# Zero-padded rotary operands, a router folded into the output projection, a down product by halves and a spread from row numbers, in a two-layer decoder trunk

### Which function is being tuned?

```python
def mla_attention(...):            # 8 heads, 128 columns without and 64 with rotation
    sc = (einsum("bqhd,bkhd->bhqk", qn, k_nope)
          + einsum("bqhr,bkr->bhqk", qr, k_rope)) * MLA_SCALE
    pr = softmax(where(k_pos <= q_pos, sc, -inf))
    return einsum("bhqk,bkhd->bqhd", pr, v) @ w_o

def moe_swiglu(x, w_router, b_router, w_gate, w_up, w_down):
    logits = x @ w_router + b_router
    top_val, top_idx = lax.top_k(logits, TOP_K)
    gates = scatter(softmax(top_val), top_idx)
    for e in range(N_EXPERTS):
        out += gates[..., e:e + 1] * swiglu(x, w_gate[e], w_up[e], w_down[e])

h = layer_norm(DN_ALPHA * h + mix, ...)
h = layer_norm(DN_ALPHA * h + ffn, ...)
```

### What does the change do?

The rotary parts of queries and keys, 64 rows, are filled up with zeros to 128 rows (POOL writes the zeros), and the scores' second product takes all 128 rows. The output projection finishes tile 0 first; tile 0's transposes and router product are issued between the projection's products of tile 1. The router has the tokens on the output rows, with both parts of its weights side by side, in place of a product with the experts on the rows that was turned back. The first expert's rows are split as soon as half of them is gathered. `moe_acc` is written after these rows' low parts. In each item's last down product the first 512 columns are finished before the second 512. The last item's spread is built from row numbers instead of transposed picks, its output is copied, spread, added and counted by halves of the columns. At seven places PE runs products whose result nobody reads (`idle_products`). The declarations of tiles and semaphores are left out.

```diff
@@ -127,7 +127,8 @@
         conv_wb = sb("conv_wb", [P, NM, 5])
         gains = sb("gains", [P, MX + 2 + 3])
         rows = sb("rows", [P, 3 * NH + NE + HR])
-        wrt_hi, wrt_lo = sb("wrt_hi", [P, KD, NE], F32R), sb("wrt_lo", [P, KD, NE], F32R)
+        wrt = sb("wrt", [P, KD, 2 * NE], F32R)
+        wrt_hi, wrt_lo = wrt[:, :, 0:NE], wrt[:, :, NE:2 * NE]
         pos_i = sb("pos_i", [P, NT], I32)
         dt_bias, a_log, d_skip = (rows[:, k * NH:(k + 1) * NH] for k in range(3))
         b_rt = rows[:, 3 * NH:3 * NH + NE]
...
@@ -481,7 +481,14 @@
 
             pool.wait_ge(cumT_ready, 1)
             g.dma_start(cum_rows, dt_T[0:NT * NH, 0:P]).then_inc(cum_out, 16)
-            with pool.Fori(0, NJ - NT) as j:
+            with pool.Fori(0, 2 * NG + NT) as j:
+                pool.wait_ge(pow_go, j + 1)
+                inverse_root(j)
+            pool.wait_ge(ln_done, 2 * NT)
+            g.memset(qr_T[ROPE:P, :, :], 0.0).then_inc(rope_pad, 1)
+            g.memset(kr_T[ROPE:P, :], 0.0).then_inc(rope_pad, 1)
+            pool.wait_ge(rope_pad, 2)
+            with pool.Fori(2 * NG + NT, NJ - NT) as j:
                 pool.wait_ge(pow_go, j + 1)
                 inverse_root(j)
 
...
@@ -544,6 +551,11 @@
 
             def tok(t):
                 return slice(t * P, (t + 1) * P)
+
+            def idle_products(bank, n):
+
+                for _ in range(n):
+                    mm(ps[:, bank, 0:2 * P], tri[:], causal_add[:], start=True, stop=True)
 
             def three(outp, a, b, first, last):
 
...
@@ -779,6 +791,7 @@
                 if s == len(steps) - NT:
                     last.then_inc(tile0_mm, 1)
 
+            idle_products(4, 9)
             to_channel_major(0, 0)
             for j in range(GU):
                 gate_up(0, j)
...
@@ -824,6 +837,7 @@
             latents(1, range(NPART, KD))
 
             for t in range(NT):
+                idle_products(7, 3 - t)
                 pe.wait_ge(kq_done, t + 1)
                 for j in range(2):
                     tr(ps[:, 4 + 2 * t, j * P:(j + 1) * P], ckv_n[:, t, j * P:(j + 1) * P], ident[:])
...
@@ -832,6 +846,7 @@
                     last = tr(ps[:, 5 + 2 * t, j * P:(j + 1) * P], q_n[:, t, j * P:(j + 1) * P], ident[:])
                 last.then_inc(kq_tr, 1)
 
+            idle_products(3, 3)
             pe.wait_ge(kqT_done, NT)
             for u in range(9):
                 pe.wait_ge(*full(R_KVB + u))
...
@@ -879,7 +894,7 @@
                     pe.wait_ge(v1_done, a - 1)
                 nk = (t + 1) * P
                 mm(ps[:, SCORE_BANKS[a % 4], 0:nk], qn_T[:, h, tok(t)], kn_T[:, h, 0:nk], start=True, stop=False)
-                mm(ps[:, SCORE_BANKS[a % 4], 0:nk], qr_T[0:ROPE, h, tok(t)], kr_T[0:ROPE, 0:nk], start=False, stop=True)\
+                mm(ps[:, SCORE_BANKS[a % 4], 0:nk], qr_T[:, h, tok(t)], kr_T[:, 0:nk], start=False, stop=True)\
                     .then_inc(sc_mm, 1)
 
             def weighted_values(a):
...
@@ -891,6 +906,7 @@
                                               for j in range(t + 1)]).then_inc(o_mm, 1)
 
             pe.wait_ge(qrT_done, NT)
+            pe.wait_ge(rope_pad, 2)
             for a in range(4):
                 scores(a)
             pe.wait_ge(v_done, 1)
...
@@ -907,7 +923,8 @@
             weighted_values(NA - 1)
 
             pe.wait_ge(o_done, NA)
-            for h, t in tile_by_tile(0, AH):
+            def mixer_rows(h, t):
+
                 if t == 0:
                     pe.wait_ge(*full(R_O + h))
                 for f in range(2):
...
@@ -917,17 +934,34 @@
                     last.then_inc(direct_used, 1)
                 elif h == AH - 1:
                     last.then_inc(tile0_mm, 1)
-            for t in range(NT):
-                to_channel_major(t, 2)
-
-            turned(4, NE, (wrt_hi, wrt_lo), hT_done, 6 * NT - 1, 4).then_inc(rt_mmT, 1)
-            pe.wait_ge(rt_T_ready, 1)
-            turn_back(4, NE, logits_T).then_inc(rt_mm, 1)
-
+
+            def router(t):
+
+                for k in range(KD):
+                    if k % 4 == 0:
+                        pe.wait_ge(hT_done, 2 * (2 * NT + t) + k // 4 + 1)
+                    mm(ps[:, 4 + t, 0:2 * NE], h_hi[:, k, tok(t)], wrt[:, k, :], start=(k == 0), stop=False)
+                    last = mm(ps[:, 4 + t, 0:NE], h_lo[:, k, tok(t)], wrt_hi[:, k, :], start=False, stop=(k == KD - 1))
+                last.then_inc(rt_mm, 1)
+
+            for h in range(AH):
+                mixer_rows(h, 0)
+            for h in range(4):
+                mixer_rows(h, 1)
+            to_channel_major(0, 2)
+            mixer_rows(4, 1)
+            mixer_rows(5, 1)
+            router(0)
+            mixer_rows(6, 1)
+            mixer_rows(7, 1)
+            idle_products(3, 9)
+            to_channel_major(1, 2)
+            router(1)
+            idle_products(6, 3)
             pe.wait_ge(chosen_done, 1)
-            mm(ps[:, 5, 0:NE], stri[:], chosen[:, 0, :], start=True, stop=True)
-            group(ps[:, 5, NE:2 * NE], [(stri[:], chosen[:, 1, :]), (ones[:], chosen[:, 0, :])])
-            mm(ps[:, 5, 2 * NE:3 * NE], ones[:], chosen_sum[:], start=True, stop=True).then_inc(pos_mm, 1)
+            mm(ps[:, 5, 2 * NE:4 * NE], stri[:], chosen[:].rearrange("p t e -> p (t e)"), start=True, stop=True)
+            mm(ps[:, 5, 4 * NE:6 * NE], ones[:], chosen[:].rearrange("p t e -> p (t e)"), start=True, stop=True)\
+                .then_inc(pos_mm, 1)
 
             def gather(i):
 
...
@@ -935,6 +969,8 @@
                 for k in range(KD):
                     last = group(ps[:, 2 + k // 4, (k % 4) * P:(k % 4 + 1) * P],
                                  [(h_tok[:, t, k * P:(k + 1) * P], pick[:, t, :]) for t in range(NT)])
+                    if k == 3:
+                        last.then_inc(gat_half, 1)
                 last.then_inc(m_gat, 1)
 
             def next_rows(i):
...
@@ -1008,16 +1045,22 @@
                 pe.wait_ge(x_e_ready, i + 1)
                 next_rows(i)
                 down_moe(NC - 2, (1,))
-                down_moe(NC - 1)
-
-            pe.wait_ge(last_pick, NT)
-            for t in range(NT):
-                last = tr(ps[:, 4, t * P:(t + 1) * P], pick[:, t, :], ident[:])
-            last.then_inc(last_tr, 1)
+                pe.wait_ge(m_hT, i * NC + NC)
+                for f in range(2):
+                    for j in range(DN):
+                        r = AT["dn", NC - 1, j]
+                        split_moe(r)
+                        last = three(ps[:, f, :], (hid_hi[:, (NC - 1) % 2, j, :], hid_lo[:, (NC - 1) % 2, j, :]),
+                                     part(S_MOE + r, f * 512, (f + 1) * 512), False, j == DN - 1)
+                        if f == 1:
+                            last.then_inc(parts_used, 1)
+                    if f == 0:
+                        last.then_inc(y_half, 1)
+
             pe.wait_ge(last_scat, 1)
-            pe.wait_ge(m_yec, n_items + 1)
-            for t in range(NT):
-                for f in range(2):
+            for f in range(2):
+                pe.wait_ge(y_last, f + 1)
+                for t in range(NT):
                     mm(ps[:, 2 * t + f, :], scat[:, t, :], y_e[:, f * 512:(f + 1) * 512], start=True, stop=True)\
                         .then_inc(m_sc, 1)
 
...
@@ -1259,24 +1302,28 @@
                     out_T(a - 2)
             out_T(AH * NT - 2)
             out_T(AH * NT - 1)
-            for r in range(EARLY):
+            for r in range(EARLY - 1):
                 high(R_MOE + r, S_MOE + r)
-            for t in range(NT):
-                h_high(t, 2)
+            h_high(0, 2)
+            high(R_MOE + EARLY - 1, S_MOE + EARLY - 1)
+            h_high(1, 2)
 
             act.wait_ge(gap_done, 1)
             A(gap_e[:], gap[:], ACT.Exp).then_inc(gap_exp, 1)
 
-            def expert_rows_high(i):
-                act.wait_ge(m_gat, i + 1)
+            def expert_rows_high(i, gathered=None):
                 for b in range(2):
+                    if b == 0 and gathered is not None:
+                        act.wait_ge(gathered, 1)
+                    else:
+                        act.wait_ge(m_gat, i + 1)
                     A(h_hi[:, 4 * b:4 * b + 4, 0:P], ps[:, 2 + b, :].rearrange("p (k c) -> p k c", k=4), ACT.Copy)\
                         .then_inc(m_xehi, 1)
 
             act.wait_ge(route_done, 1)
             n_extra = act.value_load(ctl[0:1, 0:1], min_val=0, max_val=MAX_EXTRA)
             n_items = act.snap(n_extra + NE)
-            expert_rows_high(0)
+            expert_rows_high(0, gat_half)
             with act.Fori(0, n_items) as i:
                 def high_moe(r):
                     sem, n = full_moe(i, r)
...
@@ -1324,12 +1371,12 @@
                         expert_rows_high(i + 1)
                     high_moe(nxt[5])
 
-            act.wait_ge(parts_used, n_items * ITEM + S_MOE)
             act.wait_ge(y_e_free, n_items + 1)
             act.wait_ge(m_rowc, n_items + 1)
```

(104 more changed lines are left out.)

### Where does the old version spend its time?

The page is one execution under the profiler, slowest core; times in us unless marked ns, Lnnn a source line. Parts: engine busy times, 40 slices in busy tenths (PEclk is TensorE's granted clock), DMA queues, the critical chain, the costliest instruction groups (busy, mean ns, idle before and its releaser), DMA issues.

```text
span 1354.0 us, 19620 instructions
## 1 busy us (share of the span) xinstructions
PE 1288.4 (95%) x6055; PEld 1038.3 (77%) x6055; DVE 1062.4 (78%) x1420; ACT 908.2 (67%) x1268; POOL 61.2 (5%) x95
## 2 busy tenths in 40 slices
PE   8999899999998899699999999999999999999996
PEld 7997677788886754578888888888788888888884
DVE  6986865555556144699899999999999998998998
ACT  5668842444443342288878878878888888888784
POOL 4000100000000000100000000000000000000000
PEclk9999898999999999799999999999999999999998
DMA  9654344565544132599999999999999999999992
GB/s 350 235 173 160 108 162 145 186 217 186 186 148 148 32 140 71 214 361 388 331 401 383 331 410 371 346 409 363 362 396 366 355 393 356 383 376 330 409 403 96
DMA packets 104909, 378.44 MB, mean 279 GB/s; under 512 B 12176, under 2 KB 12432, under 8 KB 104224
## 3 DMA queue, kind: packets, MB, share of 16 engines
q1 hardware_dynamic: 101664, 366.30, 72.3%
q0 software_dynamic: 3200, 11.57, 3.2%
HBM read 369.93 MB, written 7.90 MB: 279 GB/s over the span
## 4 chain that ended last, share of the span: by engine, by line
PE 84%; DVE 8%; ACT 3%; issue 2%; DMA 1%; POOL 1%; SPq 1%; POOLq 0%; DVEq 0%; ACTq 0%
PE ps L550 25%; PE ps L552 25%; PE ps L551 25%; PE ps L542 3%; PE ps L914 2%; PE ps L975 2%; DVE work L1376 1%; DVE w_lo L1355 1%; DVE w_lo L1369 1%; ACT w_hi L1034 1%; DMA raw<-w_xbc_dram 1%; PE ps L882 1%; POOL pow_out_t L479 1%; ACT work L1093 1%; PE ps L944 1%
## 5 line engine op out<-in xcount | busy, mean ns | idle before, releaser
L1777 DVE TENSOR_TENSOR w_lo<-raw,w_hi 128x1024 fp32r<-128x1024 f32 x528 | 635.2, 1223 | 59.1 <-ACT w_hi L1285 46.6
L1285 ACT ACTIVATE w_hi<-raw 128x1024 fp32r<-128x1024 f32 x528 | 555.6, 1060 | 101.8 <-PE ps L552 97.8
L550 PE MATMUL ps<-w_hi,h_hi 128*128 128x512 f32 (+1 forms) x976 | 392.8, 402 | 6.0 <-DVE h_lo L1546 4.4
L552 PE MATMUL ps<-w_hi,h_lo 128*128 128x512 f32 (+1 forms) x976 | 382.5, 392 | 0.0
L551 PE MATMUL ps<-w_lo,h_hi 128*128 128x512 f32 (+1 forms) x976 | 380.8, 390 | 0.0
L550 PEld LDWEIGHTS ps<-w_hi,h_hi 128*128 128x128 f32 x976 | 184.8, 189 | 41.6 <-DVE h_lo L1546 3.9
L552 PEld LDWEIGHTS ps<-w_hi,h_lo 128*128 128x128 f32 x976 | 184.6, 189 | 40.0
L551 PEld LDWEIGHTS ps<-w_lo,h_hi 128*128 128x128 f32 x976 | 185.3, 190 | 35.4
L550 PE MATMUL ps<-w_hi,hid_hi 128*128 128x512 f32 x440 | 175.7, 399 | 3.4 <-DVE hid_lo L1571 1.5
L1034 ACT ACTIVATE w_hi<-raw 128x1024 fp32r<-128x1024 f32 (+1 forms) x134 | 137.9, 1041 | 60.9 <-PE ps L552 54.3
L551 PE MATMUL ps<-w_lo,hid_hi 128*128 128x512 f32 x440 | 174.0, 395 | 0.0
(11 more groups left out here) (290 smaller groups left out, 1172.4 us busy)
## 6 DMA issues: line engine op xcount, KB each, us to landing
raw<-w_moe_gu_dram SPq DMA_DIRECT2D x356, 512.0 KB, 5.5
raw<-w_moe_dn_dram SPq DMA_DIRECT2D x176, 512.0 KB, 5.6
raw<-w_ffn_gu_dram SPq DMA_DIRECT2D x44, 512.0 KB, 4.6
raw<-w_xbc_dram SPq DMA_DIRECT2D x24, 512.0 KB, 10.3
raw<-w_ffn_dn_dram SPq DMA_DIRECT2D x22, 512.0 KB, 4.4
raw<-w_z_dram SPq DMA_DIRECT2D x16, 512.0 KB, 3.2
raw<-w_out_dram SPq DMA_DIRECT2D x16, 512.0 KB, 4.4
ln_gb<-ln_gb_dram SPq DMA_DIRECT2D x4, 1024.0 KB, 7.9
```

The lines of the kernel that those rows point to most:

```text
L550: mm(outp, a[0], b[0], start=first, stop=False)
L552: return mm(outp, a[1], b[0], start=False, stop=last)
L1285: A(w_hi[:, (S_MOE + r) % NPART, :], unit(R_MOE + r), ACT.Copy).then_inc(hi_done, 1)
L1777: TT(w_lo[:, (S_MOE + r) % NPART, :], unit(R_MOE + r), w_hi[:, (S_MOE + r) % NPART, :].bitcast(F32), ALU.subtract)\
```

### How fast was the old version?

| | |
|---|---|
| median of three runs | 1355.45 us (1354.57 to 1356.21) |
| the profiled execution | 1355.77 us, span 1354.0 us |
| PE busy | 1288.4 us (95%) |
| DVE busy | 1062.4 us (78%) |
| ACT busy | 908.2 us (67%) |
| the chain that ended last | PE 84%, DVE 8%, ACT 3%, issue 2% |
| granted TensorE clock in 40 slices, tenths | 9999898999999999799999999999999999999998 |

### What was expected?

The prediction took TensorE to bound nearly everything, with the change acting in its gaps and in the attention. Gains of 5.5 + 1.5 + 0.7 + 0.5 + 2 = 10.2 us gave 1345.5 us, range 1340 to 1351.

### Did it help?

The edit hardly moved the run time (-0.24%).

| | before | after |
|---|---|---|
| median of 18 runs each, taken together | 1356.77 us | 1352.58 us |
| ratio, with its 95% interval | | 0.9976 (0.9968 to 0.9985) |
| the profiled execution, its span | 1355.77 us, 1354.0 us | 1352.11 us, 1350.3 us |
| TensorE busy | 1288.4 us | 1292.6 us |
| granted TensorE clock, mean | 0.982 | 0.985 |

A forecast was written before the change was run, and what follows sets the result against it.

The forecast's parts named there:

- five gains: Forecast savings: attention 5.5 us, clock at the heads 1.5, clock before the dense SwiGLU 0.7, router 0.5, end 2.
- the router's term: Start of the experts: logits, picks and gather 2 to 5 us sooner, but ScalarE's copy after the `moe_acc` stores only 0.5.
- the ways to a slower time: Idle products delay real ones, `moe_acc` stores 3 us later, halved down product costs 0.7 us per item; near 1359; slower 0.04.
- The attention: Scores' second product on 128 rows: 16 scores save up to 6.6 us, of which 5.5 us should arrive.
- The clock: Filling TensorE's waits with idle products gives 1.5 us at the head products and perhaps 0.7 before the dense SwiGLU.
- The end: Last item: VectorE's serial work of some 11 us stays but begins earlier, without waiting for the root; about 2 us gained.
- the four other terms: Forecast gains besides the router's: attention 5.5 us, heads' clock 1.5, clock before the dense SwiGLU 0.7, end 2.

### Why the prediction missed its range

The forecast was 1345.5 us, from five gains; 1352.58 us was measured.

**The main cause: the lead is spent in a wait at the first expert.** The changed kernel reaches the end of the attention 7.6 us ahead (counted from the first LayerNorm), but there ScalarE must copy the previous expert's output, a dummy at the first one, and before that wait until the rows of `moe_acc` are stored. That wait grew from 0.5 to 9.1 us, TensorE ran out of split weights and idled 8.0 us, and its first nine products afterwards ran at half clock, 0.43 us instead of 0.23. With only the scaling of `moe_acc` moved into VectorE's idle time behind the second tile's row splits, the kernel took 1342.58 us, 10.0 less; the wait, the idle stretch and the clock's fall were all gone.

**The step that failed is the router's term**, forecast as a gain of 0.5 us in ScalarE's copy. From the end of the attention to that copy the kernel before needs 57.4 us (516.38 to 573.76), the changed one 63.9 (507.15 to 571.06): a loss of 6.5 us. Its parts:

- The output projection, with tile 0's transposes and router products put into it, takes 30.4 us instead of 27.75: +2.7. A router product has 8 or 16 columns, but among the projection's products they follow each other every 0.11 us, as the loads of their 128 columns of weights do.
- From there to the first gather it takes 16.5 instead of 18.3 us: -1.8, where 2 to 5 us were forecast for logits, picks and gather together. Against the projection's extra time nothing is left.
- From the first gather to the scaling 6.4 us pass instead of 3.5, since the scaling now stands behind the row splits: +2.9. The forecast saw this delay, but set it against a larger gain ahead of it.
- Issuing the stores takes 0.2 us less, but the last one lands in 8.0 us instead of 5.0: +2.8. The forecast kept 5.01 us. VectorE splits the fifth and the sixth weight unit from 561.53 on, before the stores have landed, which frees two buffers, and two weight loads are issued beside the stores; before, these splits began at 572.35, and the first load went out as the stores landed. With the scaling put back ahead of the row splits, and the loads 2.0 and 3.1 us behind the last store, the landing took 5.08 us, and the kernel 1347.03. That the loads are what slows the stores is argued from these times; no run moves the loads alone.

The forecast had named the right thing, the stores of `moe_acc` as the end of this stage, and among the ways to a slower time that they "come 3 us later". What it got wrong was the sum of the stage, counted from the end of the attention: it kept the old kernel's 5.01 us for the landing, put nothing for the 2.7 us by which the projection grows, and took 2 to 5 us as gained ahead of the gather where 1.8 were. With the router's part undone, and the other parts kept, the kernel took 1348.20 us, 8.4 less than the kernel before by the medians: the other gains do reach the end.

**The attention** was forecast at 5.5 us and gave 4.6. Its mechanism is shown: with the padding alone the stage took 22.51 us, as in the changed kernel, against 27.11 before, and the kernel 1352.84 instead of 1356.55. Of the 0.82 us forecast per pair of tiles 0.62 came; the two transposes behind the weighted values take 0.39 us where they took 0.22, which gives 0.17 back. The Trainium skill, "TensorEngine Tiling (Array Packing)", section "Key Properties", says that a change of tiling mode drains TensorE; that the 64-row product counts as such a change is an inference, but the 0.2 us on the way in and again on the way out agree with it.

**The clock** was forecast at 1.5 us for the heads and 0.7 ahead of the dense layer. The heads gave 1.4 (18.95 to 17.55 us). The size depends on the kernel compared: with the padding alone, and no idle products, the heads took 20.54 us, at the lower clock for longer. Ahead of the dense SwiGLU the clock, 0.63 to 0.69 between 225 and 235 us before, was 1.00; the rest of the way from the first LayerNorm to the first score gave 1.6 us, and no run isolates it.

**The end** was forecast at 2 us and gave 1.65. The half-column order brings forward the additions, but the spread now waits for its one-hot rows, which VectorE builds behind splits of weights for an item that never comes.

So the four other terms measured 9.25 us together, where 9.7 were forecast; only the router's term had the wrong sign, and it was large enough to take the result out of the range. Of the 9.25 us the 6.5 up to the copy are lost, and another 0.65 from the copy to the second transpose of hidden rows, where nine products ran at half clock; 2.1 are left in the two traces, behind the first addition of the first LayerNorm.

### What carries over to other kernels?

When work ahead of a stage gets faster, list everything that the stage's first instructions wait for, also waits that cost nothing so far: a wait of 0.5 us on a store became one of 9.1 as soon as the other inputs came early. Put such a side output (here a scaling of 1.2 us and its stores) where its engine idles, long before it is waited for. Sum a stage's gains and losses from one common starting point, not each in the old kernel's times.

### What did the runs show of the hardware?

A busy share in the records does not tell the clock. Ahead of the second tile's router products, of 8 and 16 columns, TensorE waited for 2.05 us and again for 0.75, with transposes between the two waits. The router products began at 545.55 us at the upper level of the clock; from 546.2 on they and the wide idle products behind them ran at the lower one. Windows of the changed kernel as above:

```profile
544.00:548.50 4.50, 3.74 (x23) 3.37 (x21) 1.44 (x3) 1.19 (x2) 1.93 (x6) 0.75 1.01 401
548.50:554.00 5.50, 5.46 (x17) 4.28 (x16) 4.49 (x28) 0.20 (x1) 0.00 (x0) 0.58 0.27 107
```

TensorE is busy for 3.74 of 4.5 us and 5.46 of 5.5, at a mean clock of 0.75 and 0.58. Whether the waits or the narrow products let the clock fall is open, as no run separates them; the first tile's router products, put between those of the output projection, ran in a stretch with a clock of 1.00 (528 to 537.6). The clock rose at about 553 us, among the idle products. In the gather that follows, from 554 to 558 us, it is 1.00: the gather's 16 products took 3.84 us, against 6.33 before, where the wait ahead of them was not filled and the clock was 0.54 to 0.60.
